# Gated DeltaNet: transposed inverse and level matrices in the opposite partition half, key scaling on GpSimd, fading of the state on ScalarE

### What does this kernel compute?

```python
def step(S, inp):
    qc, kc, vc, gc, bc = inp
    gam = jnp.cumsum(gc, axis=-1)
    dec = jnp.exp(jnp.where(tri, gam[..., :, None] - gam[..., None, :], -jnp.inf))
    a_mat = jnp.where(strict, bc[..., :, None] * dec * jnp.einsum('bhtd,bhsd->bhts', kc, kc), 0.0)
    rhs = jnp.concatenate([bc[..., None] * vc, (bc * jnp.exp(gam))[..., None] * kc], axis=-1)
    sol = lax.linalg.triangular_solve(a_mat + eye, rhs, left_side=True, lower=True, unit_diagonal=True)
    dv = vc.shape[-1]
    u = sol[..., :dv] - jnp.einsum('bhsd,bhde->bhse', sol[..., dv:], S)
    qk = jnp.einsum('bhtd,bhsd->bhts', qc, kc) * dec
    o = jnp.exp(gam)[..., None] * jnp.einsum('bhtd,bhde->bhte', qc, S) + jnp.einsum('bhts,bhse->bhte', qk, u)
    g_end = gam[..., -1:]
    S = jnp.exp(g_end)[..., None] * S + jnp.einsum('bhsd,bhse->bhde', kc * jnp.exp(g_end - gam)[..., None], u)
    return S, o
```

### What does the change do?

A second name for the two partition halves, `crossed`, is their exchange. `T`, `AL`, `AT`, the score tile `pt`, `ubuf`, `xv` and the scaled keys `kd_` of a chunk now lie in the half opposite to the chunk's `U` and `Y`. So `U'Y` goes from one row half of PE to the other column half, and its matmuls are issued alternately with those of `Y'U`, which stay in the same half. `first` also copies `U`'s start into the chunk's own half through PE and ScalarE. `gdn_keys` gains 16 matmuls that bring the keys to the opposite half and two ScalarE copies. The two key scalings (`kd_` and `KE`) move from VectorE to GpSimd, and ScalarE multiplies the state by its decay ahead of the sum, for which VectorE keeps one addition.

```diff
...
+        ktok_x = ar(KQ + 2048, TILES, 256)
+        faded = ar(KQ + 3072, 2, 2, HD)
...
         half_rows = (slice(0, HD), slice(HD, P))
+        crossed = half_rows[::-1]
...
@@ -688,6 +692,16 @@
                         mm = pe.transpose(ps[2 + tile % 2][:, P * n:P * n + P], src, ident)
                     mm.then_inc(S["kvT_psum"], 1)
                     G.filled(2 + tile % 2, "kvtok")
+                for hf in range(2):
+                    pe.wait_ge(*G.emptied(hf))
+                    for tile in (2 * hf, 2 * hf + 1):
+                        for n in range(2):
+                            for c in range(2):
+                                t = slice(P * tile + CHUNK * c, P * tile + CHUNK * c + CHUNK)
+                                o = 256 * (tile % 2) + P * n
+                                mm = pe.matmul(ps[hf][crossed[c], o:o + P], kq[:, 0, n, t], ident, start=True, stop=True)
+                    mm.then_inc(S["kvT_psum"], 1)
+                    G.filled(hf, "kvtok")
...
                     if kind == "decay":
                         pe.wait_ge(S["gr"], G.next("gr"))
                         pe.wait_ge(*G.emptied(rec))
-                        for r in half_rows:
-                            mm = pe.matmul(ps[rec][r, 0:256], lt[d][r, r],
+                        for c, r in enumerate(half_rows):
+                            mm = pe.matmul(ps[rec][crossed[c], 0:256], lt[d][r, r],
                                            Gr[d][r, :, :].rearrange("p a b -> p (a b)"), start=True, stop=True)
                         mm.then_inc(S["dec_psum"], 1)
...
                                 t = slice(P * tile + CHUNK * c, P * tile + CHUNK * c + CHUNK)
                                 for p_, h in enumerate(half_rows):
                                     if tile_needed(layer, tile):
-                                        mm = pe.matmul(ps[rec + p_][r, P * pair:P * pair + P], kq[h, 0, pair, t],
+                                        mm = pe.matmul(ps[rec + p_][crossed[c], P * pair:P * pair + P], kq[h, 0, pair, t],
                                                        kq[h, :, pair, t], start=True, stop=True)
...
                         for h in range(4):
+                            o = slice(HD * h, HD * h + HD)
                             for r in half_rows:
-                                mm = pe.matmul(ps[one_][r, HD * h:HD * h + HD], U[r, h, :], ident[r, r],
+                                pe.matmul(ps[one_][r, o], U[r, h, :], ident[r, r], start=True, stop=True)
+                            for c, r in enumerate(half_rows):
+                                mm = pe.matmul(ps[two][r, o], ident[crossed[c], crossed[c]], U[crossed[c], h, :],
                                                start=True, stop=True)
                         mm.then_inc(S["y_psum"], 1)
                         t_at[d] = S["t0"], G.filled(one_, "t0")
+                        u_at[d] = G.filled(two, "u1")
...
                         for h in range(4):
-                            for r in half_rows:
-                                mm = pe.matmul(ps[one_][r, HD * h:HD * h + HD], AL[d][k - 2][r, h, :], T[d][r, h, :],
+                            for c, r in enumerate(half_rows):
+                                x = crossed[c]
+                                mm = pe.matmul(ps[one_][r, HD * h:HD * h + HD], AL[d][k - 2][x, h, :], T[d][x, h, :],
                                                start=True, stop=True)
...
                     elif kind == "dTU":
                         pe.wait_ge(S["ym"], G.at("ym", y_at[d]))
-                        if k > 2:
-                            pe.wait_ge(S["us"], G.at("us", u_at[d]))
-                        if k < LEVELS:
-                            for h in range(4):
-                                for r in half_rows:
-                                    mm = pe.matmul(ps[one_][r, HD * h:HD * h + HD], U[r, h, :], Y[d][r, h, :],
-                                                   start=True, stop=True)
-                            mm.then_inc(S["dt_psum"], 1)
-                            t_at[d] = S["ts"], G.filled(one_, "ts")
+                        pe.wait_ge(S["us" if k > 2 else "u1"], G.at("us" if k > 2 else "u1", u_at[d]))
                         pe.wait_ge(*G.emptied(two))
                         for h in range(4):
+                            o = slice(HD * h, HD * h + HD)
+                            if k < LEVELS:
+                                for c, r in enumerate(half_rows):
+                                    mm = pe.matmul(ps[one_][crossed[c], o], U[r, h, :], Y[d][r, h, :],
+                                                   start=True, stop=True)
+                                if h == 3:
+                                    mm.then_inc(S["dt_psum"], 1)
+                                    t_at[d] = S["ts"], G.filled(one_, "ts")
                             for r in half_rows:
-                                mm = pe.matmul(ps[two][r, HD * h:HD * h + HD], Y[d][r, h, :], U[r, h, :],
-                                               start=True, stop=True)
+                                mm = pe.matmul(ps[two][r, o], Y[d][r, h, :], U[r, h, :], start=True, stop=True)
                         mm.then_inc(S["du_psum"], 1)
                         u_at[d] = G.filled(two, "us")
...
                         pe.wait_ge(S["us"], G.at("us", u_at[d]))
                         pe.wait_ge(*G.emptied(one_))
                         for h in range(4):
-                            for r in half_rows:
-                                mm = pe.matmul(ps[one_][r, HD * h:HD * h + HD], U[r, h, :],
+                            for c, r in enumerate(half_rows):
+                                mm = pe.matmul(ps[one_][crossed[c], HD * h:HD * h + HD], U[r, h, :],
                                                kvtok[r, tile, 256 + HD * h:256 + HD * h + HD], start=True, stop=True)
...
-                        r = half_rows[c]
+                        r, x = half_rows[c], crossed[c]
...
-                                mm = pe.matmul(ps[rec][h, P + HD * pair:P + HD * pair + HD], kd_[r, q, :],
-                                               ubuf[r, d, HD * q:HD * q + HD], start=True, stop=True)
+                                mm = pe.matmul(ps[rec][h, P + HD * pair:P + HD * pair + HD], kd_[x, q, :],
+                                               ubuf[x, d, HD * q:HD * q + HD], start=True, stop=True)
...
+                for hf in range(2):
+                    sc.wait_ge(S["kvT_psum"], G.next("kvT_psum"))
+                    sc.copy(ktok_x[:, 2 * hf:2 * hf + 2, :], ps[hf][:, :].rearrange("p (a b) -> p a b", a=2)).then_inc(
+                        S["kvtok"], G.up("kvtok"))
...
+                        sc.copy(Us[d][i % 2].rearrange("p a b -> p (a b)"), ps[two][:, 0:256]).then_inc(
+                            S["u1"], G.up("u1"))
...
+                        c = k if d == 0 else 1 - k
+                        if k == 0:
+                            sc.wait_ge(S["qg"], G.next("qg"))
+                        if (d, i, k) == (0, 0, 0):
+                            sc.wait_ge(S["state_zero"], G.next("state_zero"))
+                        if (i, k) != (0, 0):
+                            sc.wait_ge(S["gdn_s"], G.at("gdn_s", s0 + 2 * (2 * i + k - 1) + d + 1))
+                        for pair in range(2):
+                            m = act_(faded[:, d, pair, :], S_[:, d, pair, :], ACT.Copy,
+                                     scale=eend[:, d, i % 3, pair, c:c + 1])
+                        m.then_inc(S["faded"], G.up("faded"))
...
-                    elif kind == "prep":
-                        k_ = kvtok[:, tile, 0:256].rearrange("p (h e) -> p h e", h=4)
-                        tt(kd_, k_, rep(erb[:, d, tile, :], 2, HD), ALU.mult).then_inc(S["kd"], G.up("kd"))
...
-                        if k == LEVELS - 1:
-                            k_ = kvtok[:, tile, 0:256].rearrange("p (h e) -> p h e", h=4)
-                            tt(KE[d], k_, rep(eg[:, d, tile, :], 2, HD), ALU.mult).then_inc(S["ke"], G.up("ke"))
...
-                        for pair in range(2):
-                            m = stt(S_[:, d, pair, :], S_[:, d, pair, :], eend[:, d, i % 3, pair, c:c + 1],
-                                    ps[rec][:, P + HD * pair:P + HD * pair + HD], ALU.mult, ALU.add)
-                        m.then_inc(S["gdn_s"], G.up("gdn_s"))
+                        v.wait_ge(S["faded"], G.next("faded"))
+                        tt(S_[:, d, :, :], faded[:, d, :, :], ps[rec][:, P:2 * P].rearrange("p (a b) -> p a b", a=2),
+                           ALU.add).then_inc(S["gdn_s"], G.up("gdn_s"))
...
+                for c, r in enumerate(half_rows):
+                    for d in range(2):
+                        tt(erb[crossed[c], d, :, :], eg[r, 2 + d, :, :], gsm[r, 5, :, 4 * d:4 * d + 4], ALU.mult)
+                    m = cp(beta_x[crossed[c], :, :], gsm[r, 5, :, :])
```

(53 more changed lines are left out.)

### Where does the old version spend its time?

The page is one execution under the profiler, slowest core; times in us unless marked ns, Lnnn a source line. Parts: engine busy times, 40 slices in busy tenths (PEclk is TensorE's granted clock), DMA queues, the critical chain, the costliest instruction groups (busy, mean ns, idle before and its releaser), DMA issues.

```text
span 2216.6 us, 58037 instructions
## 1 busy us (share of the span) xinstructions
PE 2096.0 (95%) x26890; PEld 1462.8 (66%) x26890; DVE 455.6 (21%) x1059; ACT 367.9 (17%) x825; POOL 159.5 (7%) x234
## 2 busy tenths in 40 slices
PE   6999789899999999999988898899999999999997
PEld 2575458744444444445655697798888879988887
DVE  1056345611000000011544264200000100000000
ACT  3013443312000000001144232310000001000000
POOL 0002036210000000000011450000000000000000
PEclk8999789989999999998998899899999999999999
DMA  9222440072222222222233502299999999999995
GB/s 344 57 70 73 152 152 5 4 180 76 76 76 76 76 76 76 76 67 58 85 111 111 151 4 77 94 357 363 356 362 346 368 344 365 359 347 366 360 363 211
DMA packets 216215, 403.01 MB, mean 182 GB/s; under 512 B 12193, under 2 KB 82849, under 8 KB 215841
## 3 DMA queue, kind: packets, MB, share of 16 engines
q1 hardware_dynamic: 215968, 399.23, 52.1%
HBM read 398.13 MB, written 1.05 MB: 180 GB/s over the span
## 4 chain that ended last, share of the span: by engine, by line
PE 90%; ACT 3%; DMA 3%; DVE 2%; issue 2%; POOL 1%; SPq 0%; DVEq 0%; ACTq 0%; POOLq 0%
PE ps L1178 20%; PE ps L1041 14%; PE ps L1234 10%; PE ps L621 7%; PE ps L1060 7%; PE ps L617 4%; PE ps L1000 4%; PE ps L556 2%; DMA ring<-in_w_mod 2%; PE ps L1184 2%; PE ps L814 2%; PE ps L832 2%; PE ps L1206 1%; PE ps L825 1%; PE ps L572 1%
## 5 line engine op out<-in xcount | busy, mean ns | idle before, releaser
L1178 PE MATMUL ps<-ring,arena 128*32 128x256 f32 x7936 | 447.1, 379 | 2.1 <-issue 1.3
L1178 PEld LDWEIGHTS ps<-ring,arena 128*32 128x32 f32 x7936 | 369.9, 110 | 59.9 <-issue 7.1
L1041 PE MATMUL ps<-aT,ring 128*128 128x512 f32 x704 | 302.7, 593 | 3.4 <-ACT aT L1341 3.4
L1041 PEld LDWEIGHTS ps<-aT,ring 128*128 128x128 f32 x704 | 133.4, 190 | 172.6 <-issue 170.6
L1234 PE MATMUL ps<-ring,arena 128*32 128x256 f32 x4224 | 235.7, 379 | 1.5 <-issue 1.5
L1234 PEld LDWEIGHTS ps<-ring,arena 128*32 128x32 f32 x4224 | 191.9, 110 | 38.1 <-issue 3.6
L621 PE MATMUL ps<-aT,ring 128*128 128x512 f32 (+1 forms) x448 | 172.0, 543 | 5.9 <-ACT aT L1341 5.9
L1060 PE MATMUL ps<-arena,ring 128*128 128x512 f32 x352 | 151.3, 592 | 1.6 <-DVE arena L2059 1.6
L2040 DVE SCALAR_TENSOR_TENSOR hT<-ps,mcol,hT 128x256 f32<-128x256 f32 x104 | 43.6, 477 | 512.0 <-PE ps L1149 311.3
L621 PEld LDWEIGHTS ps<-aT,ring 128*128 128x128 f32 x448 | 85.7, 194 | 89.6 <-issue 81.7
L1060 PEld LDWEIGHTS ps<-arena,ring 128*128 128x128 f32 x352 | 66.8, 190 | 86.1 <-issue 83.7
(11 more groups left out here) (246 smaller groups left out, 2002.3 us busy)
## 6 DMA issues: line engine op xcount, KB each, us to landing
ring<-in_moe_gu SPq DMA_DIRECT2D x352, 512.0 KB, 6.3
ring<-in_moe_down SPq DMA_DIRECT2D x176, 512.0 KB, 6.0
ring<-in_w_mod SPq DMA_DIRECT2D x96, 512.0 KB, 7.0
ring<-in_w_in SPq DMA_DIRECT2D x44, 512.0 KB, 3.7
ring<-in_ffn_gu SPq DMA_DIRECT2D x44, 512.0 KB, 3.5
ring<-in_ffn_down SPq DMA_DIRECT2D x22, 512.0 KB, 3.2
ring<-in_w_out SPq DMA_DIRECT2D x8, 512.0 KB, 12.9
ring<-in_w_out SPq DMA_DIRECT2D x16, 256.0 KB, 11.4
```

Source lines behind the costliest of these rows:

```text
L1041: mm = pe.matmul(ps[banks[2 * u + x]][:, :], w[:, k4, P * x:P * x + P], aT[:, k, :], start=(k == 0), stop=(k == KD - 1))
L1178: mm = pe.matmul(out, x, ring[:, s[0]:s[0] + 2, c0:c0 + P], start=first, stop=(k == KD - 1), skip_group_check=True)
```

### What were the times without the change?

| | us |
|---|---|
| time, median of 3 runs | 2219.39 (2218.59 to 2220.38) |
| time of the profiled execution | 2218.41 |
| its span | 2216.6 |
| PE busy | 2096.0 (95%) |
| DVE busy | 455.6 (21%) |
| ACT busy | 367.9 (17%) |
| POOL busy | 159.5 (7%) |
| of the chain that ended last: PE | 90% |
| PE busy, 380 to 430 us (GDN of layer 0) | 46.67 |
| DVE, ACT, POOL busy, 380 to 430 us | 28.64, 17.68, 14.24 |

### What was expected?

PE was taken as the GDN stage's limit, busy 46.67 of 50 us. Per layer 8.5 - 3 - 1 - 3 + 1, the last for VectorE's relief and shorter state update, about 2 us saved: 2215.5 us, range 2206 to 2225.

### Did it help?

Run time stayed within half a per cent, up by 0.31%.

| | before | after |
|---|---|---|
| median, 20 runs each, us | 2219.84 | 2225.45 |
| lowest and highest, us | 2210.14, 2233.56 | 2219.68, 2233.32 |
| span of the profiled execution, us | 2216.6 | 2225.3 |

The ratio after to before is 1.0031 (95% interval 1.0019 to 1.0043), 6.9 us at the time of before; the medians differ by 5.6 us.

What follows compares the result with a forecast made beforehand.

Steps and rivals of the forecast that it cites:

- four quarters work at twice the rate: PE in the GDN stage: matmuls rotating through all four 64x64 quarters take 17 ns each, against 31 ns on two.
- about 8.5 us per layer: `dTU`, levels 2 to 5: at most 13 us saved per layer, about 8.5 us left after short waits.
- short waits for VectorE and ScalarE: `T` comes later, with `U`: additions and copy cost 0.8 us for a round's two `decay`/`kk` levels, 0.3 us for others.
- 0.47 us per group of 16 matmul instructions: GDN stage before the change: groups follow each other after 0.47 us, 29 ns an instruction, read as PE being the limit.
- the 27 us named: Gross saving of rotating `dTU` in levels 2 to 5: at most 13 us per layer, given as 27 us in all.
- The extra copy behind `first`: Added copy of `U`'s start into the chunk's own half, behind `first`: a cost of about 1 us per layer.
- The crossing of the keys: 32 new PE instructions before the scores, 1.9 us at 59 ns; with their copies about 3 us per layer.
- The waits for GpSimd: Four more GpSimd operations, 2.9 us, between mask and next `decay` input use up the slack: some 3 us per layer lost.
- The way to the slower side: PE waits for GpSimd every round, quarters do not overlap, 4 us per layer of new work: 2227 us; chance of slower 0.14.

### Why was the prediction wrong?

The prediction was 2215.5 us (2206 to 2225), a little faster; the kernel became 0.31% slower, 2225.45 us.

**The main cause.** The faster matmuls ran into the supply of PE's own instructions, which come in packets of 16,384 bytes, 256 instructions (a "page"). In the DeltaNet stage (from the first matmul of `first` to the first exponentials of GLA) PE is busy 8.5 and 9.1 us less per layer (94.98 to 86.49 and 91.31 to 82.23 us), but page gaps, idle times that end 1.2 to 1.6 us after such a packet has landed, grew from 1.9 and 4.4 us to 9.4 and 13.8 us, and other gaps from 1.3 and 1.4 to 4.2 and 4.1 us. So the saving was lost, and the stage grew by 2.2 and 3.3 us (98.8 and 97.7 to 100.9 and 101.0 us). What shows the cause: with 1024 instructions per layer fewer (two heads in one matmul, half of the weight loads left out, same columns, same elementwise work), page gaps fell to 3.9 and 4.1 us and the changed stage from 100.9 and 101.0 us to 91.6 and 90.0 us, below the old kernel with the same edit (95.1 and 91.5 us). The time did not show it: with this edit the changed kernel was still no faster than the old one (2209.13 and 2207.3 us).

**What made it slower and not only equal** is shown in part. The transposing matmuls ahead of the stage added 2.5 us per layer with no gain to pay for them. The growth of the stage is of the size (1.3 to 4.3 us) by which it moved when only code ahead of it was left out, which moves the borders, so its exact size says little. With these matmuls and the alternation both taken out the ratio to the old kernel went from 1.0031 to 1.0001 (0.9988 to 1.0015).

**That four quarters work at twice the rate** was right. Matmuls of `U'Y` and `Y'U` start 15 ns apart instead of 29. The Trainium skill ("TensorEngine Tiling (Array Packing)", Key Properties) says that different tiles of the array work independently of each other, and this trace agrees. What I had not seen is that part of the overlap comes without alternating: with `U'Y` and `Y'U` issued one after the other (and the keys not crossed) PE was busy 88.46 and 87.15 us, with the alternation 84.29 and 83.00 us, before the change 94.98 and 91.31 us.

**The step that failed** is the net gain of "about 8.5 us per layer" for the levels: 13 us less of matmul time, of which only short waits for VectorE and ScalarE, 4.5 us, were taken off. PE's busy time fell as much as that, but its idle time grew by 10.7 and 12.4 us, of which 7.5 and 9.4 us are page gaps, a term that the sum did not have. I read the 0.47 us per group of 16 matmul instructions as PE's pace alone. It was, but the supply was hardly faster: where PE stood still at two borders in a row, pages of 256 matmuls, weight loads and waits came 3.5 to 4.9 us apart, and the old kernel took 3.5 to 4.6 us for most of its own. So there was little to gain, and the gaps of 0.59 and 0.71 us that the chain of the old kernel already had were this limit's first sign.

**The sums.** Twice 13 us are 26 us and not the 27 us named, and the terms add up to 2.5 us per layer, where 2 were taken. Neither changes the forecast's direction.

**The extra copy behind `first`**, put at about 1 us per layer, was priced by its time and not by its instructions. Its matmuls are nearly all of the 130 matmul and 130 weight-load instructions by which the list of the stage grew, about one page. At about 4 us a page that would be up to 4 us per layer, an estimate for where the supply sets the pace; no run took them out.

**The crossing of the keys**, put at about 3 us per layer, was right: 2.5 us in each layer between `gdn_keys` and `decay`. Leaving it out gave these 2.4 and 2.7 us back there, but of the time only 1.8 us by the ratios to the old kernel (1.0023 in place of 1.0031), and the intervals overlap.

**The waits for GpSimd**, put at about 3 us per layer, were right in kind and too large: GpSimd's stretch from the mask to the next `decay` input grew by 1.4 us and not by 2.9, and PE had one wait of 1.1 us in layer 0 and none of note in layer 1. With fewer instructions, and so fewer page gaps, the one wait grew to 2.2 us. With the key scalings and the fading back on VectorE the ratio was 1.0038 in place of 1.0031, so moving them neither cost nor gave anything that can be seen.

**The alternation** of `U'Y` and `Y'U` was meant to be where the gain lies. It takes 4.2 us of PE's busy time per layer, and the page gaps and other gaps take them back. That it costs time is not shown: without it the ratio was 1.0020 in place of 1.0031 and, without the crossing, 1.0001 in place of 1.0023 (2217.92 against 2222.34 us, measured side by side), each time with intervals that overlap, and the two stages of the second pair were 200.9 us without it and 200.2 us with it. The other gaps were 1.6 to 4.6 us per layer shorter without it.

**The way to the slower side** that I named, GpSimd holding PE up in every round and no overlap of the quarters, did not happen. Its 2227 us is near the measured time for other reasons: 2.5 us of crossing and 2.2 to 3.3 us of stage in each layer are 10.5 us in the profiled pair, whose spans differ by 8.7 us; the parts in between took 1.8 us less.

What stays open: why a packet starts 2.0 to 2.7 us after the border before it in the longest gaps and 1.1 to 1.7 us after it at many others, and how much of the stage's growth is the 6.9 us at the lower clock that the profile of the changed kernel showed in layer 0. A run that only adds instructions to PE's list was not tried.

### What carries over to other kernels?

Where PE works through many small matmuls, count its instructions as well as its time: here 256 matmul, weight-load and wait instructions took 3.5 to 4.9 us where PE stood still at both ends, and a change that only makes each matmul faster gained nothing there. Look for idle times marked "issue" that end 256 instructions apart; fewer and wider matmuls (here 128 columns for 64) then pay more than faster ones. Work that a new layout needs ahead of the stage (here 16 transposing matmuls and two copies, 2.5 us) must be paid from what is left.

### What did the runs show of the hardware?

- An instruction packet took 0.9 to 1.5 us, started 2.0 to 2.7 us after the border before it where PE stood still longest, and PE went on 1.2 to 1.6 us after its landing when it had run dry. Gaps of 1.45, 1.45 and 1.83 us stood in three pages on end.
- PE starts matmuls of free quarters ahead of their place in the program, so two groups that use different quarters overlap in part without being issued alternately (busy time of the stage in layer 0 94.98 us before, 88.46 us so, 84.29 us when alternated). The first matmul of the next group started 0.17 us before the last of the group ahead of it.
- The lower clock followed long gaps: from 408.8 to 418.8 us PE was busy 6.43 us (9.16 us in the kernel before, where the clock stayed up), and then the granted clock was 0.5 from 418.8 to 425.7 us, where four matmul instructions of `dTU` took 0.11 us instead of 0.06.
